# A decoder step on eight cores: new tokens' heads in two column halves of TensorE, first loads on two queues, another order of the latents

## The chip, the cores and the metric

One Trainium2 chip, all 8 cores, each running the same program on its own share of the work and talking to no other core. The metric is the device time in microseconds (us) of the slowest core. Everything is computed in 32-bit floats.

## The reference

One inference step of one layer, for a prompt of 1024 tokens (16 meta tokens go in front) and for 8 running sequences with 8 new tokens and 4096 cached positions each:

```
proj = rms_norm(x) @ w_in
u_pool, q_lat, c_kv, k_r, gate_logits = split(proj)      # 512, 384, 256, 32, 2 * 1024 columns
q = rms_norm(rope(rms_norm(q_lat) @ w_uq))               # 8 heads of 96 (64 + 32 rotary)
c = rms_norm(c_kv);  k = rms_norm([c @ w_uk, rope(k_r)]) # the latents and the keys
attn = softmax(q k^T * SCALE) over prompt, or cache + new tokens, times the values c @ w_uv
pool = (means over 2, 4, 8, 16 positions - u_pool) @ w_pool_map * pool_scale
h = x + (sigmoid(gates) * [pool, attn], summed) @ w_o
y = h + relu(rms_norm(h) @ w_ff1) ** 2 @ w_ff2
```

## The kernel before, in words

Each core owns two blocks of 64 prompt tokens and one running sequence, but computes the keys of all prompt tokens. Its tokens stand as columns of a transposed x of 1104 columns. They form nine tiles, numbered by position: tile 0 is the core's own 128 tokens, tile 1 is a narrow one of 48 rows (8 new tokens, 24 that fill, 16 meta tokens), tiles 2 to 8 are the 896 other prompt tokens. The features, 1024, are eight chunks of 128 rows, k = 0 to 7.

**The front.** SP's queue loads, in this order: the small table of column scales (cols, 12 KB), the first 336 columns of x's chunk 0 (up to the end of tile 2, 168 KB), the weights of the latents for chunk 0 (w_raw, 672 columns, 336 KB; 288 columns are for the key latents and 384 for the query latents), the rest of x's chunk 0 (768 columns, 384 KB), then for each further chunk x (552 KB) and weights (336 KB). For each part ScalarE writes a rounded copy of the scaled x (xh, line 1092) and of the key weights (wh, 1096) and squares x (1099); VectorE writes the scaled own columns (xg, 1440), what rounding left of x (xl, 1446) and of the weights (wl, 1450). TensorE then does, for each chunk: the query latents (line 550, six records: each 32-bit matmul shows as two), the own tile's latents (543 and 544), and for tiles 1 to 8 three matmuls each (line 537: xh with wh, xh with wl, xl with wh), 24 in all. Ahead of tile 1 it waits for wh, wl and the first piece of xl, in chunk 0 ahead of tile 3 for the rest of xl (721).

**The latents.** When the sums stand, VectorE scales tile after tile out of PSUM (norm_lat, 1303 to 1325). The list EVICTED gives the order; a count of finished tiles is a semaphore on which others wait by the place in that list. Between them VectorE takes the projections from PSUM (take, line 1413 for the first four). TensorE meanwhile runs project(0), project(1) and so on (line 653, weights from an eight-slot ring that SP fills); project(3) writes the PSUM bank of tile 1's latents, so it waits for norm_lat(1).

**The heads.** For each of nine places p, in the order 5, 7, 0, 1, 2, 3, 4, 6, 8 of tiles, TensorE turns the latents (578), multiplies keys out of them (keys_and_queries: lines 594 for tile 1 and 600 for the others) and, for tiles 0 and 1, the queries (614); ScalarE copies the keys (1022) and queries (1026) from PSUM to SBUF, VectorE rotates and normalises them (1368 to 1390), and TensorE turns the heads (633). Projections stand between these steps as other work. For tile 1, keys are four matmuls of 128 rows by 48 columns with 256 elements, queries six with 384: the two halves of the heads go to different PSUM columns of the same 48 partitions.

After that come the attention over the cache, the prompt's attention, the output projection and the MLP, which the change doesn't touch, save for two semaphores that are merged into others with the same order of events.

The lines that set the order in chunk 0 are these:

```
parts = [(0, 0, SOON), (0, SOON, XCOLS)] + [(k, 0, XCOLS) for k in range(1, KD)]
sp.dma_start(cols[:], A["cols"])
sp.dma_start(x_raw[:, 0, 0:SOON], A["xT"][:, 0, 0:SOON])
sp.dma_start(w_raw[:, 0, :], A["w_lat"][:, 0, :])
sp.dma_start(x_raw[:, 0, SOON:XCOLS], A["xT"][:, 0, SOON:XCOLS])
```

Of the kernel before, what the change touches and what calls it, by code (L numbers as in the profile page):

```python
# [8 lines left out]

# [13 lines left out]
P = 128  # L23
# [5 lines left out]
H = 8  # L29
# [18 lines left out]
NEG = -1e30  # L48
HQ = H * NNEW


# [30 lines left out]
ORDER = (5, 7, 0, 1, 2, 3, 4, 6, 8)  # L82
EVICTED = (5, 2, 7, 0, 3, 4, 1, 6, 8)
WIDE = XCOLS - SM_AT
# [64 lines left out]
def program(nc, A, Y):  # L149
# [108 lines left out]

             "zeroed", "ident", "warm", "gqk", "again", "index", "cleared",

# [7 lines left out]
             "wq_h", "wq_l", "qt_p", "qt_c", "qr_c", "new_p", "new_c", "s_tp", "s_tc0", "s_tc1", "s_krt", "s_krc", "s_rope", "s_ropec", "s_kn", "s_sq",  # L268
             "s_ss", "s_sum", "s_krsq", "s_krss", "s_var", "s_sd", "s_rinv", "s_scaled", "eps",
             "s_lmax", "s_lt", "s_top", "s_spread", "s_peak", "s_shift", "s_exp", "s_den", "s_ctx", "s_rden", "s_ctxn", "s_ctxt", "s_ctxc",  # L270
# [23 lines left out]
    AT_OWN, AT_NEW = ORDER.index(0), ORDER.index(1)  # L294
    SOON = TILES[2][0] + TILES[2][1]

    parts = [(0, 0, SOON), (0, SOON, XCOLS)] + [(k, 0, XCOLS) for k in range(1, KD)]
    through = lambda k: k + 2
    part_in = lambda k, a: (S["late_in"], 16) if a else (front_in[k], 32 if k else 16)
    raw_in = lambda k: (front_in[k], 32) if k else (S["cols_in"], 32)  # L300

# [53 lines left out]
    with nc.Block() as block:  # L355

        @block.sync
        def _(sp):
            sp.dma_start(cols[:], A["cols"]).then_inc(S["cols_in"], 16)

            sp.dma_start(x_raw[:, 0, 0:SOON], A["xT"][:, 0, 0:SOON]).then_inc(front_in[0], 16)
            sp.dma_start(w_raw[:, 0, :], A["w_lat"][:, 0, :]).then_inc(S["cols_in"], 16)
            sp.dma_start(x_raw[:, 0, SOON:XCOLS], A["xT"][:, 0, SOON:XCOLS]).then_inc(S["late_in"], 16)
            for k in range(1, KD):
# [37 lines left out]
        def _(pool):  # L402
# [113 lines left out]
            pool.wait_ge(S["proj"], T_UKT)  # L516
            nc.gpsimd.tensor_tensor(s_krsq[:], kr_past[:], kr_past[:], ALU.mult).then_inc(S["s_krsq"], 1)
            pool.wait_ge(S["po"], KD)
# [13 lines left out]
        def _(pe):  # L532
# [48 lines left out]
            def keys_and_queries(p):  # L581
# [20 lines left out]
                if i < 2:  # L602
                    at = 0 if i == 0 else OWN
                    pe.wait_ge(S["q_d"], 4 + NQ)
                    pe.wait_ge(S["uq_in"], 16)
                    if i == 0:
                        pe.wait_ge(S["c_n"], NT)
                    else:
                        pe.wait_ge(S["cleared"], 4)
                        pe.wait_ge(S["q_c"], 2)  # L610
                        pe.wait_ge(*copied(3))
                    for half in range(2):
                        for k in range(3):
                            last = nc.tensor.matmul(ps[0:r, 2 + half, 0:4 * QK], qlT[:, k, at:at + r],  # L614
                                                    w_uq[:, k, half * 4 * QK:(half + 1) * 4 * QK], start=k == 0, stop=k == 2)
                last.then_inc(S["qk_p"], 1)
# [87 lines left out]
            for k in range(KD):  # L704
                pe.wait_ge(*raw_in(k))
                pe.wait_ge(S["xo"], k + 1)
                query_latents(k)
                own_latents(k)
                pe.wait_ge(S["wh"], k + 1)
                pe.wait_ge(S["wl"], k + 1)  # L710
                for i in range(1, NT):
# [7 lines left out]
                    if i == 1:  # L719
                        pe.wait_ge(S["xl"], 1 if k == 0 else through(k))  # L720
                    if i == 3 and k == 0:
                        pe.wait_ge(S["xl"], 2)
                    last = latents(i, k)
# [58 lines left out]
            def scores(hd):  # L782
# [4 lines left out]
                elif hd == 1:  # L787
                    pe.wait_ge(S["again"], 1)
# [214 lines left out]
        def _(act):  # L1003
# [12 lines left out]
            def copy_keys(p):  # L1016
# [3 lines left out]
                if p >= 2:  # L1020
                    act.wait_ge(S["t_p"], turns_of(p - 2)[-1] + 1)
                nc.scalar.activation(qk[0:r, p % 2, 1, :, 0:NOPE], ps[0:r, 6, :].rearrange("p (h d) -> p h d", d=NOPE), ACT.Copy
                                     ).then_inc(S["k_c"], 1)
                if i < 2:
                    for half in range(2):
                        nc.scalar.activation(qk[0:r, p % 2, 0, 4 * half:4 * half + 4, :],
                                             ps[0:r, 2 + half, 0:4 * QK].rearrange("p (h d) -> p h d", d=QK), ACT.Copy).then_inc(S["q_c"], 1)

# [45 lines left out]
            def spread_new_queries():  # L1074
# [5 lines left out]
                for j in range(GT):  # L1080
                    nc.scalar.activation(qrz[ROPE * j:ROPE * (j + 1), j, :].rearrange("p (h q) -> p h q", h=H), qT[NOPE:QK, :, NEW_AT:QCOLS],
                                         ACT.Copy).then_inc(S["qr_c"], 1)

            act.wait_ge(S["ident"], 1)
            nc.scalar.activation(rstd_b[:, 0:1], ones[:, 0:1], ACT.Sqrt).then_inc(S["warm"], 1)
            act.wait_ge(S["cols_in"], 16)
            for n, (k, a, b) in enumerate(parts):
# [11 lines left out]
                nc.scalar.activation(sq_sum[:, a:b] if k == 0 else x_sq[:, k % 2, a:b], x_raw[:, k % XBUF, a:b], ACT.Square).then_inc(S["sq"], 1)  # L1099
            act.wait_ge(S["wq_in"], 16)  # L1100
            for half in range(2):
# [106 lines left out]
            for g in range(NG):  # L1208
                for j in range(GT):
# [13 lines left out]
                    if t == GT + 2:  # L1223
                        nc.scalar.activation(qT[0:QK, 1:H:2, OWN:NEW_AT], qT[0:QK, 1:H:2, 0:BLOCK], ACT.Copy).then_inc(S["again"], 1)
                    if j == 2 and g == NG - 1:
# [30 lines left out]
        def _(dve):  # L1256
# [292 lines left out]
            for g in range(NG):  # L1549
# [23 lines left out]
                if g == 0:  # L1573
                    dve.wait_ge(S["s_krsq"], 1)
                    nc.vector.tensor_reduce(s_krss[:], s_krsq[:], AX.X, ALU.add).then_inc(S["s_krss"], 1)
# [217 lines left out]
```

## Time and profile before

| | |
|---|---|
| runs before | 392.53, 392.53, 393.73 us, median 392.53 |
| the profiled execution | 394.21 us, span of its slowest core 392.3 us |
| spans of the eight cores | 389.9 to 392.3 us |
| granted TensorE clock | 1.000 on all cores |
| TensorE busy, slowest core | 381.0 us, 97% |
| ScalarE, VectorE, GpSimd busy | 129.8, 164.6, 42.0 us |
| read from HBM | 65.25 MB |

The span runs from a core's first to its last instruction; the execution's own time is 1.9 us more. Engines are PE (TensorE), PEld (its weight loads), ACT (ScalarE), DVE (VectorE), POOL (GpSimd), SP; a q behind the name is the engine's sequencer. L12 is line 12 of the kernel. An arrow between tiles names the written tile and then the read ones; in a row of stretches the granted clock, the share of the DMA engines and GB/s come last; an arrow behind idle time names what ended it.

### The profile page before, as it was taken

To read this page: it belongs to the slowest core of one execution; us is meant where nothing else is said; L and a number is where in the kernel's file an instruction comes from. 1 tells how busy PE (TensorE), PEld (TensorE's weight loads), DVE (VectorE), ACT (ScalarE), POOL (GpSimd) and SP (SyncE) were. 2 spreads that over 40 slices of the span, in tenths; PEclk is the share of its full clock that TensorE was granted. 3 is DMA by queue.
4 is the path that set the end of the run, shared out by engine and by line. 5 is a ranking of instruction groups with operands and counts; after the bars stand their busy time and mean duration, and the time that the engine had idled before them with its cause. 6 is when DMAs were issued, how large, how long until landed. Compare 5 with 4: busy or idle time off the path is not lost.

```text
span 392.3 us, 7286 instructions; the slowest of 8 cores (389.9 to 392.3 us)
## 1 busy us (share of the span) xinstructions
PE 381.0 (97%) x2953; PEld 361.0 (92%) x2953; DVE 164.6 (42%) x403; ACT 129.8 (33%) x287; POOL 42.0 (11%) x78
## 2 busy tenths in 40 slices
PE   3999999999999999999999999999999999999996
PEld 3899999778999999999988886899999999999996
DVE  1566686265745567666546634533000000000002
ACT  3556413247568665554452321112000000000000
POOL 1040107211734000010000000000000000000000
PEclk9999999999999999999999999999999999999999
DMA  7997189994472580000000000099889898988841
GB/s 162 313 309 219 58 224 307 323 358 141 137 114 72 136 297 2 0 2 3 1 2 0 2 0 2 0 276 309 239 282 298 271 295 272 285 290 289 272 167 58
DMA packets 20135, 66.55 MB, mean 170 GB/s; under 512 B 2484, under 2 KB 4196, under 8 KB 19972
## 3 DMA queue, kind: packets, MB, share of 16 engines
q1 hardware_dynamic: 18342, 60.63, 49.4%
q0 software_dynamic: 1760, 5.45, 5.7%
q8 instruction: 24, 0.39, 0.4%
q14 instruction: 9, 0.07, 0.1%
HBM read 65.25 MB, written 0.82 MB: 168 GB/s over the span
## 4 chain that ended last, share of the span: by engine, by line
PE 93%; DVE 3%; DMA 2%; issue 1%; ACT 1%; SPq 0%; DVEq 0%; ACTq 0%
PE ps L979 15%; PE ps L988 15%; PE ps L653 8%; PE ps L770 7%; PE ps L537 6%; PE ps L771 6%; PE ps L849 5%; PE ps L961 4%; PE ps L600 3%; PE ps L633 2%; PE ps L614 2%; PE ps L797 2%; PE ps L695 2%; PE ps L888 2%; DMA x_raw<-in_xT 2%; PE ps L856 1%
## 5 line engine op out<-in xcount | busy, mean ns | idle before, releaser
L979 PE MATMUL ps<-hg,ring 128*128 128x136 f32 x512 | 64.4, 279 | 0.0
L988 PE MATMUL ps<-z,ring 128*128 128x136 f32 x512 | 64.2, 279 | 0.0
L979 PEld LDWEIGHTS ps<-hg,ring 128*128 128x128 f32 x512 | 61.6, 190 | 0.0
L988 PEld LDWEIGHTS ps<-z,ring 128*128 128x128 f32 x512 | 61.5, 190 | 0.0
L1646 DVE SCALAR_TENSOR_TENSOR z<-ps,rstd_h 128x136 f32<-128x136 f32 x32 | 9.5, 299 | 100.3 <-PE ps L979 100.3
L1253 ACT ACTIVATE z<-z 128x136 f32<-128x136 f32 x32 | 10.0, 315 | 102.8 <-PE ps L988 101.4
L653 PE MATMUL ps<-xg,ring 128*128 128x136 f32 (+1 forms) x320 | 42.6, 286 | 0.6 <-DVE c_sm L1324 0.6
L653 PEld LDWEIGHTS ps<-xg,ring 128*128 128x128 f32 x320 | 40.3, 190 | 2.6 <-issue 1.9
L1214 ACT ACTIVATE s_sq<-ps 128x512 f32<-128x512 f32 x32 | 19.1, 597 | 25.7 <-PE ps L771 25.7
L770 PE MATMUL ps<-wqh,s_ch 128*128 128x320 f32 x64 | 22.2, 346 | 0.0
L537 PE MATMUL ps<-wh,xh 128*128 128x288 f32 x64 | 21.2, 332 | 0.9 <-DVE xl L1446 0.9
L1563 DVE TENSOR_REDUCE s_ss<-s_sq 128x8 f32<-128x512 f32 x32 | 21.6, 675 | 0.0
L849 PE MATMUL ps<-c_keys,pT 128*128 128x258 f32 x80 | 20.4, 387 | 0.0
L770 PE MATMUL ps<-wqh,s_cl 128*128 128x320 f32 x64 | 20.1, 313 | 0.0
L770 PE MATMUL ps<-wql,s_ch 128*128 128x320 f32 x64 | 19.9, 312 | 0.0
L537 PE MATMUL ps<-wl,xh 128*128 128x288 f32 x64 | 19.9, 312 | 0.0
L537 PE MATMUL ps<-wh,xl 128*128 128x288 f32 x64 | 19.8, 309 | 0.0
L771 PE MATMUL ps<-wqh,s_cl 128*128 128x256 f32 x64 | 18.0, 281 | 0.0
L771 PE MATMUL ps<-wql,s_ch 128*128 128x256 f32 x64 | 18.0, 281 | 0.0
L771 PE MATMUL ps<-wqh,s_ch 128*128 128x256 f32 x64 | 18.0, 281 | 0.0
L1378 DVE TENSOR_REDUCE st<-hsq 128x8 f32<-128x768 f32 (+2 forms) x9 | 10.1, 1127 | 15.0 <-ACT hsq L1039 15.0
L1559 DVE TENSOR_TENSOR s_sum<-ps,s_rope 128x64 f32<-128x64 f32 x32 | 7.2, 224 | 22.0 <-ACT s_sq L1214 17.0
(260 smaller groups left out, 685.9 us busy)
## 6 DMA issues: line engine op xcount, KB each, us to landing
ring<-in_stream SPq DMA_DIRECT2D x95, 512.0 KB, 5.4
x_raw<-in_xT SPq DMA_DIRECT2D x7, 552.0 KB, 7.8
w_raw<-in_w_lat SPq DMA_DIRECT2D x8, 336.0 KB, 9.2
w_uq<-in_w_uq SPq DMA_DIRECT2D x1, 1152.0 KB, 13.9
x_own<-in_xT SPq DMA_DIRECT2D x1, 544.0 KB, 7.5
wq<-in_w_uk SPq DMA_DIRECT2D x1, 512.0 KB, 11.0
wpm<-in_w_pool_map SPq DMA_DIRECT2D x1, 512.0 KB, 16.0
out_yT<-y_out SPq DMA_DIRECT2D x2, 204.0 KB, 2.0
```

The source lines that it names most:

```text
L537: last = nc.tensor.matmul(ps[:, bank, 0:KVR], x[:, k % 2, keys], w[:, k, :], start=k == 0 and n == 0 and bank in (0, 1, 4), stop=k == KD - ...
L600: last = nc.tensor.matmul(ps[:, 6, :].rearrange("p (a n) -> p a n", a=2), c[:, p % 2, rc, :], halves(w, rc), start=rc == 0 and n == 0, sto ...
L653: last = nc.tensor.matmul(ps[:, project_bank(n), SIDE:SIDE + hi - lo], slot(n)[:, k * P:(k + 1) * P], xg[:, k, lo:hi], start=k == 0, stop= ...
L770: nc.tensor.matmul(ps[:, bank, 0:KV + HQ], keys, w[:, rc, 0:KV + HQ], start=first, stop=end)
L771: last = nc.tensor.matmul(ps[:, bank + 1, 0:KV], keys, w[:, rc, KV + HQ:2 * KV + HQ], start=first, stop=end)
L849: nc.tensor.matmul(ps[:, context_bank(hd), 0:AUG], of[:, at:at + P], c_meta[:] if t == META_TILE else c_keys[:, t, 0:AUG], start=t == 0, s ...
L961: last = nc.tensor.matmul(ps[:, 5 + j % 2, 0:TOK], slot(T_O + j)[:, k * P:(k + 1) * P], merged[:, k, :], start=k == 0, stop=k == KD - 1)
L979: last = nc.tensor.matmul(ps[:, 3 + f % 3, 0:TOK], slot(w1_tile(f))[:, k * P:(k + 1) * P], hg[:, k, :], start=k == 0, stop=k == KD - 1)
L988: last = nc.tensor.matmul(ps[:, j // 3, (j % 3) * TOK:(j % 3 + 1) * TOK], slot(w2_tile(f))[:, j * P:(j + 1) * P], z2[:, f % 2, :], start=f ...
L1214: nc.scalar.activation(s_sq[:, t % 2, :].rearrange("p (a n) -> p a n", a=2), ps[:, 3 + 2 * (t % 2):5 + 2 * (t % 2), 0:KV], ACT.Square).the ...
L1378: nc.vector.tensor_reduce(st[0:r, p, 0, a:2 * H], hsq[0:r, a * QK:2 * H * QK].rearrange("p (h d) -> p h d", d=QK), AX.X, ALU.add).then_inc ...
L1563: nc.vector.tensor_reduce(s_ss[:, H * t:H * (t + 1)], s_sq[:, t % 2, :].rearrange("p (h d) -> p h d", d=NOPE), AX.X, ALU.add).then_inc(S[" ...
```

## The change

In the front, SP's queue no longer loads cols; it loads of the first weights only the 288 columns of the key latents, and the rest of x's chunk 0 in two pieces of 384 columns. ScalarE's queue loads cols and the 384 columns of the query latents, ahead of ScalarE's first activation. TensorE's query latents of chunk 0 wait for the latter alone, its own latents for the former; tiles 3 to 5 wait for the second piece of xl and tiles 6 to 8 for the third. For tile 1, the second half of the heads goes to partitions 64 to 111 instead of the same 48, and the six query matmuls alternate between the halves; ScalarE copies the keys in two instructions. In EVICTED tile 1 goes ahead of tiles 3 and 4, and VectorE's list of steps with it.

```
-EVICTED = (5, 2, 7, 0, 3, 4, 1, 6, 8)
+EVICTED = (5, 2, 7, 0, 1, 3, 4, 6, 8)
...
+    MID = TILES[5][0] + TILES[5][1]
-    parts = [(0, 0, SOON), (0, SOON, XCOLS)] + [(k, 0, XCOLS) for k in range(1, KD)]
-    through = lambda k: k + 2
+    parts = [(0, 0, SOON), (0, SOON, MID), (0, MID, XCOLS)] + [(k, 0, XCOLS) for k in range(1, KD)]
+    through = lambda k: k + 3
...
-            sp.dma_start(cols[:], A["cols"]).then_inc(S["cols_in"], 16)
             sp.dma_start(x_raw[:, 0, 0:SOON], A["xT"][:, 0, 0:SOON]).then_inc(front_in[0], 16)
-            sp.dma_start(w_raw[:, 0, :], A["w_lat"][:, 0, :]).then_inc(S["cols_in"], 16)
-            sp.dma_start(x_raw[:, 0, SOON:XCOLS], A["xT"][:, 0, SOON:XCOLS]).then_inc(S["late_in"], 16)
+            sp.dma_start(w_raw[:, 0, 0:KVR], A["w_lat"][:, 0, 0:KVR]).then_inc(S["wq_in"], 16)
+            sp.dma_start(x_raw[:, 0, SOON:MID], A["xT"][:, 0, SOON:MID]).then_inc(S["late_in"], 16)
+            sp.dma_start(x_raw[:, 0, MID:XCOLS], A["xT"][:, 0, MID:XCOLS]).then_inc(S["last_in"], 16)
...
+            act.dma_start(cols[:], A["cols"]).then_inc(S["cols_in"], 16)
+            act.dma_start(w_raw[:, 0, KVR:LAT], A["w_lat"][:, 0, KVR:LAT]).then_inc(S["w0_in"], 16)
             act.wait_ge(S["ident"], 1)
...
                         for half in range(2):
-                            last = nc.tensor.matmul(ps[0:r, 6, half * KV:(half + 1) * KV], cT1[:, rc, :], wq[:, rc, half * KV:(half + 1) * KV],
-                                                    start=rc == 0 and half == 0, stop=rc == 1, skip_group_check=True)
+                            last = nc.tensor.matmul(ps[HALF * half:HALF * half + r, 6, half * KV:(half + 1) * KV], cT1[:, rc, :],
+                                                    wq[:, rc, half * KV:(half + 1) * KV], start=rc == 0, stop=rc == 1, skip_group_check=True)
...
-                    for half in range(2):
-                        for k in range(3):
-                            last = nc.tensor.matmul(ps[0:r, 2 + half, 0:4 * QK], qlT[:, k, at:at + r],
+                    for half, k in itertools.product(range(2), range(3)) if i == 0 else ((n % 2, n // 2) for n in range(6)):
+                        to = HALF * half * i
+                        last = nc.tensor.matmul(ps[to:to + r, 2 + half, 0:4 * QK], qlT[:, k, at:at + r],
...
+                    nc.scalar.activation(qk[0:r, p % 2, 1, 0:4, 0:NOPE], keys[0:r, 0:4], ACT.Copy)
+                    nc.scalar.activation(qk[0:r, p % 2, 1, 4:H, 0:NOPE], keys[HALF:HALF + r, 4:H], ACT.Copy).then_inc(S["k_c"], 1)
...
             low_turned(0)
+            take(1)
+            norm_lat(1)
             norm_lat(3)
             norm_lat(4)
             deviation_of_latents()
-            take(1)
-            norm_lat(1)
             norm_lat(6)
```

## Rows read from the trace of the kernel before

**Rows 1.** Spans and granted clocks of three of the cores:

```profile
core 0: 392.3 us, clock 1.000
...
core 3: 390.6 us, clock 1.000
...
core 7: 392.1 us, clock 1.000
```

**Rows 2.** A wait of PE on core 0: us in total, times, longest:

```profile
PE ps L653 <- DVE c_sm L1324: 0.6, 1, 0.6
```

**Rows 3.** Stretches of core 0: length, busy us of PE, PEld, DVE, ACT, POOL, ...:

```profile
6.00:10.00 4.00, 3.76 (x16) 3.76 (x16) 0.46 (x1) 1.65 (x3) 0.00 (x0) 1.00 0.94 246
...
17.00:25.00 8.00, 8.00 (x65) 8.00 (x64) 5.98 (x8) 4.16 (x6) 2.09 (x4) 1.00 1.02 313
```

**Rows 4.** The timeline of core 0, first 16 us: start, duration, instruction, idle before:

```profile
0.75 1.28 ACT L1085 ACT_TABLE_LOAD   x1 [0.75 <-PEq L1766]
...
1.67 0.43 SPq L362 DMA_DIRECT2D w_raw<-in_w_lat  x1
...
4.99 0.44 ACT L1092 ACTIVATE xh<-x_raw,cols 128x176 fp32r<-128x176 f32 x1 [2.74 <-DMA x_raw<-in_xT]
...
6.24 1.73 PE L550 MATMUL ps<-xg,w_raw 128*128 128x136 f32 x6 [6.24 <-DMA w_raw<-in_w_lat]
...
11.27 0.61 PE L537 MATMUL ps<-wh,xh 128*128 128x288 f32 x1 [0.90 <-DVE xl L1446]
...
12.21 1.08 ACT L1092 ACTIVATE xh<-x_raw,cols 128x944 fp32r<-128x944 f32 x1 [1.38 <-DMA w_raw<-in_w_lat]
...
14.45 0.45 DVE L1450 TENSOR_TENSOR wl<-w_raw,wh 128x288 fp32r<-128x288 f32 x1
...
15.28 0.32 PE L537 MATMUL ps<-wl,xh 128*128 128x288 f32 x1
```

**Rows 5.** The timeline of core 3, first 16 us, four of its rows:

```profile
7.07 1.73 PE L550 MATMUL ps<-xg,w_raw 128*128 128x136 f32 x6 [7.07 <-DMA w_raw<-in_w_lat]
...
12.39 0.29 PE L537 MATMUL ps<-wh,xh 128*128 128x288 f32 x1
...
14.11 0.45 DVE L1450 TENSOR_TENSOR wl<-w_raw,wh 128x288 fp32r<-128x288 f32 x1
...
15.06 0.40 PE L537 MATMUL ps<-wh,xh 128*128 128x288 f32 x1
```

**Rows 6.** The timeline of core 4, TensorE's wait inside chunk 0:

```profile
10.70 0.40 PE L537 MATMUL ps<-wh,xh 128*128 128x288 f32 x1 [0.54 <-DVE xl L1446]
...
10.94 0.29 PE L537 MATMUL ps<-wl,xh 128*128 128x288 f32 x1
```

**Rows 7.** The chain that ended last, core 0: start, duration, pieces of matmuls:

```profile
83.28 1.86 PE ps L594 x8
85.14 3.87 PE ps L614 x12
...
202.13 1.46 PE ps L856 x12
...
235.89 7.06 PE ps L888 x64
```

**Rows 8.** The same chain, VectorE's steps ahead of project(3):

```profile
54.88 0.85 DVE c_keys L1324 x2
...
55.80 0.50 DVE u_line L1413 x5
56.30 0.43 DVE c_sm L1324
```

**Rows 9.** The timeline of core 0 around tile 1's heads:

```profile
89.05 0.59 ACT L1022 ACTIVATE qk<-ps 48x512 f32<-48x512 f32 x1 [3.96 <-PE ps L614]
...
95.87 1.75 DVE L1390 TENSOR_TENSOR qk<-qk,st 48x1536 f32<-48x1536 f32 x1
...
98.06 0.95 PE L633 MATMUL ps<-ident,qk 48*96 48x48 f32 x16
```

More of the change, by code:

```diff
@@ L8 @@
 from contextlib import ExitStack
+import itertools
 import numpy as np
@@ L49 @@
 HQ = H * NNEW
+HALF = P // 2
 BLOCK = SEQ // (2 * CORES)
@@ L257, in program @@
     names = ("wq_in", "uq_in", "cols_in", "late_in", "tables_in", "xo_in", "wpm_in", "prefix_in", "mask_in", "kr_in", "stored", "y_stored",
-             "zeroed", "ident", "warm", "gqk", "again", "index", "cleared",
+             "zeroed", "ident", "warm", "gqk", "w0_in", "index", "cleared",
              "xh", "wh", "sq", "xo", "xl", "wl", "sq_sum", "x_used", "lat_p", "q_a", "q_d",
@@ L268, in program @@
              "wq_h", "wq_l", "qt_p", "qt_c", "qr_c", "new_p", "new_c", "s_tp", "s_tc0", "s_tc1", "s_krt", "s_krc", "s_rope", "s_ropec", "s_kn", "s_sq",
-             "s_ss", "s_sum", "s_krsq", "s_krss", "s_var", "s_sd", "s_rinv", "s_scaled", "eps",
+             "s_ss", "s_sum", "last_in", "s_krss", "s_var", "s_sd", "s_rinv", "s_scaled", "eps",
              "s_lmax", "s_lt", "s_top", "s_spread", "s_peak", "s_shift", "s_exp", "s_den", "s_ctx", "s_rden", "s_ctxn", "s_ctxt", "s_ctxc",
@@ L295, in program @@
     SOON = TILES[2][0] + TILES[2][1]
-    parts = [(0, 0, SOON), (0, SOON, XCOLS)] + [(k, 0, XCOLS) for k in range(1, KD)]
-    through = lambda k: k + 2
-    part_in = lambda k, a: (S["late_in"], 16) if a else (front_in[k], 32 if k else 16)
-    raw_in = lambda k: (front_in[k], 32) if k else (S["cols_in"], 32)
+    MID = TILES[5][0] + TILES[5][1]
+    parts = [(0, 0, SOON), (0, SOON, MID), (0, MID, XCOLS)] + [(k, 0, XCOLS) for k in range(1, KD)]
+    through = lambda k: k + 3
+    part_in = lambda k, a: (S["late_in" if a == SOON else "last_in"], 16) if a else (front_in[k], 32 if k else 16)
+    raw_in = lambda k: (front_in[k], 32) if k else (S["wq_in"], 16)
     found = {name: n + 1 for n, name in enumerate(("vx", "vb", "rx", "ev", "mm", "mv", "ss_bn", "ss0", "v", "rb", "tot", "sd"))}
@@ L516, in _ @@
             pool.wait_ge(S["proj"], T_UKT)
-            nc.gpsimd.tensor_tensor(s_krsq[:], kr_past[:], kr_past[:], ALU.mult).then_inc(S["s_krsq"], 1)
+            nc.gpsimd.tensor_tensor(s_krsq[:], kr_past[:], kr_past[:], ALU.mult).then_inc(S["ones"], 1)
             pool.wait_ge(S["po"], KD)
@@ L611, in keys_and_queries @@
                         pe.wait_ge(*copied(3))
-                    for half in range(2):
-                        for k in range(3):
-                            last = nc.tensor.matmul(ps[0:r, 2 + half, 0:4 * QK], qlT[:, k, at:at + r],
-                                                    w_uq[:, k, half * 4 * QK:(half + 1) * 4 * QK], start=k == 0, stop=k == 2)
+                    for half, k in itertools.product(range(2), range(3)) if i == 0 else ((n % 2, n // 2) for n in range(6)):
+                        to = HALF * half * i
+                        last = nc.tensor.matmul(ps[to:to + r, 2 + half, 0:4 * QK], qlT[:, k, at:at + r],
+                                                w_uq[:, k, half * 4 * QK:(half + 1) * 4 * QK], start=k == 0, stop=k == 2)
                 last.then_inc(S["qk_p"], 1)
@@ L704, in _ @@
             for k in range(KD):
-                pe.wait_ge(*raw_in(k))
+                if k == 0:
+                    pe.wait_ge(S["w0_in"], 16)
+                else:
+                    pe.wait_ge(*raw_in(k))
                 pe.wait_ge(S["xo"], k + 1)
                 query_latents(k)
+                if k == 0:
+                    pe.wait_ge(*raw_in(k))
                 own_latents(k)
@@ L720, in _ @@
                         pe.wait_ge(S["xl"], 1 if k == 0 else through(k))
-                    if i == 3 and k == 0:
-                        pe.wait_ge(S["xl"], 2)
+                    if i in (3, 6) and k == 0:
+                        pe.wait_ge(S["xl"], i // 3 + 1)
                     last = latents(i, k)
@@ L787, in scores @@
                 elif hd == 1:
-                    pe.wait_ge(S["again"], 1)
+                    pe.wait_ge(S["meta_c"], 2)
                     pe.wait_ge(S["s_sq"], NPAGE - 1)
@@ L1021, in copy_keys @@
                     act.wait_ge(S["t_p"], turns_of(p - 2)[-1] + 1)
-                nc.scalar.activation(qk[0:r, p % 2, 1, :, 0:NOPE], ps[0:r, 6, :].rearrange("p (h d) -> p h d", d=NOPE), ACT.Copy
-                                     ).then_inc(S["k_c"], 1)
+                keys = ps[:, 6, :].rearrange("p (h d) -> p h d", d=NOPE)
+                if i == 1:
+                    nc.scalar.activation(qk[0:r, p % 2, 1, 0:4, 0:NOPE], keys[0:r, 0:4], ACT.Copy)
+                    nc.scalar.activation(qk[0:r, p % 2, 1, 4:H, 0:NOPE], keys[HALF:HALF + r, 4:H], ACT.Copy).then_inc(S["k_c"], 1)
+                else:
+                    nc.scalar.activation(qk[0:r, p % 2, 1, :, 0:NOPE], keys[0:r], ACT.Copy).then_inc(S["k_c"], 1)
                 if i < 2:
                     for half in range(2):
+                        to = HALF * half * i
                         nc.scalar.activation(qk[0:r, p % 2, 0, 4 * half:4 * half + 4, :],
-                                             ps[0:r, 2 + half, 0:4 * QK].rearrange("p (h d) -> p h d", d=QK), ACT.Copy).then_inc(S["q_c"], 1)
+                                             ps[to:to + r, 2 + half, 0:4 * QK].rearrange("p (h d) -> p h d", d=QK), ACT.Copy).then_inc(S["q_c"], 1)
             def square_heads(p):
@@ L1099, in _ @@
                 nc.scalar.activation(sq_sum[:, a:b] if k == 0 else x_sq[:, k % 2, a:b], x_raw[:, k % XBUF, a:b], ACT.Square).then_inc(S["sq"], 1)
-            act.wait_ge(S["wq_in"], 16)
+            act.wait_ge(S["wq_in"], 32)
             for half in range(2):
@@ L1223, in _ @@
                     if t == GT + 2:
-                        nc.scalar.activation(qT[0:QK, 1:H:2, OWN:NEW_AT], qT[0:QK, 1:H:2, 0:BLOCK], ACT.Copy).then_inc(S["again"], 1)
+                        nc.scalar.activation(qT[0:QK, 1:H:2, OWN:NEW_AT], qT[0:QK, 1:H:2, 0:BLOCK], ACT.Copy).then_inc(S["meta_c"], 1)
                     if j == 2 and g == NG - 1:
@@ L1573, in _ @@
                 if g == 0:
-                    dve.wait_ge(S["s_krsq"], 1)
+                    dve.wait_ge(S["ones"], 3)
                     nc.vector.tensor_reduce(s_krss[:], s_krsq[:], AX.X, ALU.add).then_inc(S["s_krss"], 1)
```

## The prediction

> **What bounds the kernel now.** The page comes first: TensorE is busy for 381.0 of 392.3 us, so a microsecond counts only where TensorE would otherwise wait or work. The list of cores comes next, since the slowest of eight is the metric: cores 0 and 7 stand 1.5 to 1.7 us above core 3, the slowest of the other six [rows 1]. The profiled execution took 394.21 us; without those two late cores it would be 394.21 - 1.7 = 392.5, which is the median of the runs, 392.53. So I take core 3's span, 390.6, plus 1.9 around it, as the ordinary run, and the late cores as something that some executions have.
>
> Then the waits of TensorE: on core 0 it waits for the first weights, for the rest of xl in chunk 0 (both below), 0.6 us for tile 1's latents (c_sm) ahead of project(3) [rows 2], and hardly again. Every later end shifts with what happens before it.
>
> The stretches show why the front is worth reading by core. The granted clock reads 1.00 throughout, but the pace has two levels: 16 matmuls in 3.76 busy us at first, 0.24 each, and 65 in 8.00 later, 0.12 each [rows 3]; these are TensorE's 1.2 and 2.4 GHz. On core 0 TensorE starts at 6.24, waits 0.9 us until 11.27 and shows the short records only from 15.28 [rows 4]; core 3 starts later, at 7.07, does not wait, and has them at 12.39 [rows 5]. Core 0 loses its 1.7 us here: a wait at the low level, and a late rise.
>
> The last thing to see is chunk 1. On core 3 wl of chunk 1 is done at 14.11 + 0.45 = 14.56 and TensorE begins that chunk's latents at 15.06; on core 0 x and weights of chunk 1 are there at 12.21 and wl at 14.90 [rows 4, 5]. From 15.06 on core 3 has 390.6 - 15.06 = 375.5 us to go. For core 0 the same remainder puts the beginning at 392.3 - 375.5 = 16.8.
>
> **The front.** Removed from SP's queue: cols and the 384 columns of query weights. Added there: one more piece of x. So four issues stand ahead of x's chunk 1 as before, and with the same bytes in all; its data can come earlier only because the transfer engines get more to do at first: the first two issue times now bring 168 + 144 KB from SP and 12 + 192 KB from ScalarE, 516 KB, where they brought 12 + 168 KB. No row shows an issue on ScalarE's queue. The nearest is SP's, 0.43 [rows 4]: two of them in front of the table load end it at about 0.75 + 0.86 + 1.28 = 2.9, and ScalarE sits idle for 2.74 us until 4.99, so 0.86 is hidden. The bounds are 0 and twice the 2.74, since beyond that xh itself is late.
>
> The first matmul used to have 12 + 168 + 336 = 516 KB in front of it and now needs 372 KB, with at most the 144 KB of key weights beside them, and both its parts are issued 0.45 earlier, by one issue of SP; I estimate a start at about 5.5 on core 0's scale, between 5.8 (the issue time alone) and 5.0. What follows it is covered at first: wh and wl of chunk 0 need 0.9 us after the weights, TensorE's own and query latents take longer. The second piece of xl holds half of the old rest, with 192 KB less in front of it, so xl of tiles 3 to 5 should be ready between 8.4 and 9.4, where TensorE arrives at about 9.2; the third piece is needed only 2.2 us later. Core 0's wait of 0.9 should be gone or nearly so. The extra piece costs ScalarE and VectorE a few tenths more each, in front of the 1.38 us for which ScalarE is idle before chunk 1 [rows 4].
>
> But the start is not what the sum gets. Core 3 needed 15.06 - 7.07 = 8.0 us from its first matmul to chunk 1; from 5.5 that is 13.5, and wl of chunk 1 was not there before 14.56, or 14.90 on core 0. **TensorE will get a new wait** of about 1 us for wl of chunk 1 (line 1450), and chunk 1 begins when the data allow it. I take 0.4 us off core 0's 14.90 for the better filled transfer engines: 14.5 on the slowest core, 0.56 less than core 3 now. Its bounds are 14.9 (nothing earlier) and 13.5 (TensorE alone decides). Behind the waiting matmuls only TensorE's own queue stands; SP's loads of chunk 4 wait for chunk 0's xl, which is not later.
>
> **Side by side.** Tile 1's keys take 8 records in 1.86 us, 0.2325 each, its queries 12 in 3.87, 0.3225 each, one behind the other: 5.73 us on the path [rows 7]. The kernel already has matmuls of 64 columns that alternate between the two halves of the columns: line 856 does 12 records of 258 elements in 1.46 us, 0.122 each, and line 888 64 records of 256 elements in 7.06, 0.110 each [rows 7]. Against 0.2325 for 256 elements that is a factor of 0.52 for a short run and 0.47 for a long one. With 0.52 the 5.73 become 2.98, 2.75 less. By counting, where the first and last records of a run have no partner (5 times 0.2325 and 7 times 0.3225, 3.42), it is 2.31 less. I take 2.5; the bounds are 0, if 48 columns do not pair as 64 do, and 3.0, the long run's factor on all.
>
> The Trainium skill says in "TensorEngine Tiling (Array Packing)", section "Key Properties", that changing the tiling mode drains TensorE. Before line 856 the chain shows no such gap as a piece; by the rule the change would gain less only if the 48-column matmuls did not already run in that mode, and no run here shows whether they do. With a drain at each end of, as an estimate, one pace of 0.23 it would gain 0.5 less, 389.3.
>
> Who is late next? The turned heads of tile 1 (line 633, at 98.06) need the normalised rows of line 1390, done at 95.87 + 1.75 = 97.62 [rows 9]. That chain hangs on the end of the queries as TensorE's own way there does, so both move up together; it has 0.44 us to spare. ScalarE's keys in two instructions instead of one at 0.59 cost at most an instruction's fixed part: from 176 columns in 0.44 to 944 in 1.08 [rows 4] that part is 0.29. So 0.15 is left, and I cost it at nothing; without that cover it would be up to 0.3.
>
> **The order.** c_sm is done at 56.30 + 0.43 = 56.73, behind the two tiles of 0.85 and take(1) of 0.50 [rows 8]. In the new order it comes at about 54.88 + 0.50 + 0.43 = 55.8, and TensorE, whose wait of 0.6 ended 0.14 after it, is free at 56.23. The wait goes whole, 0.6, with nearly 0.3 to spare. Tiles 3 and 4 are then 0.93 later in VectorE's list; their PSUM banks and rows are next touched by the queries of tile 0 and by places 5 and 6 of the heads, many projections later. VectorE's next steps come no later, as the list has the same work in it. The bounds are 0.5 and 0.6.
>
> **The sum.** 14.5 + 375.5 - 2.5 - 0.6 = 386.9 for the slowest core, with 1.9 around it 388.8 us. Against the profiled execution, 394.21, that is 1.7 (late cores) + 0.6 (front) + 2.5 + 0.6 = 5.4 less; against the median 3.7 less.
>
> **The rivals.**
> (1) The pairs do not overlap: 48 columns may not count as half the array. For it: no row shows 48. Against it: the second half starts at partition 64, as in line 888. Time 388.8 + 2.5 = 391.3. Chance 0.07.
> (2) ScalarE's queue brings the weights no earlier, because the table load goes first (1.28 us) or its issues are slow, and a core still rises late. Core 0's 16.8 less its wait of 0.9 is 15.9; 15.9 + 375.5 - 3.1 + 1.9 = 390.2. For it: the load starts at 0.75 and nothing shows where it stands with DMA issues ahead. Chance 0.15.
> (3) The data of chunk 1 come a full 1.4 us earlier than on core 0 and TensorE alone decides, 13.5: 387.8. Against it: the bytes are the same. Chance 0.12.
> (4) **The other side.** The new wait ahead of chunk 1 costs TensorE its clock. On core 0 a wait of 0.9 at the low level was followed by a late rise, and its low stretch was 6.24 to 15.0, 8.8 us, which costs half of that, 4.4: 388.8 + 4.4 = 393.2, slower than before. It decides from a low stretch of 7.4 us, where the 3.7 us are eaten. Against it: on core 4 a wait of 0.54 at the high level left the records short, 0.29 [rows 6], and so did the 0.6 ahead of project(3). But neither is 1 us. Chance 0.05.
>
> **How the numbers follow.** The forecast of 388.8 has 0.61. Its terms reach from 388.8 - 0.5 (pairs) - 0.6 (front) to 388.8 + 0.4 (front) + 0.5 (pairs). With (2) and (3) the range is 387.6 to 390.6; left out are (1), (4) and small tails, under 2 in 10. A measurement of this kernel can tell about 0.3%, 1.2 us: faster than 391.35 are the forecast, (2), (3) and half of (1), 0.91; (4) stands mostly within it and lies beyond 393.7 if the low stretch is longer than core 0's, so 0.06 for the same and 0.03 for slower.
>
> **What would show it.** Right: line 594 in 1.0 to 1.2 us and line 614's twelve of 48 columns in 2.0 to 2.3; no wait for c_sm; TensorE's first matmul a good half microsecond earlier; a new wait for wl of chunk 1, with short records behind it; spans of the cores closer together. Wrong: 48-column records at 0.23 each, a first matmul not before 6.2, or long records (0.44) after 14 us on any core.

## The result and the profile after

The changed kernel takes 388.56 us (median of four runs); the kernel before, beside it, 393.0. In one of the four, of 412.13 us, two cores of one die ran at a lower clock; such runs are left out of the ratios and of all that is compared below, and the other three took 388.37 to 388.59. The ratio is 0.9884, with a 95% interval of 0.9859 to 0.9908. The forecast was 388.8. The profiled execution took 388.59 us, 5.62 less than the one of before. The eight cores now stand together, where two of before stood 1.5 to 1.7 us above core 3 [rows 1]:

```profile
core 0: 386.7 us, clock 1.000
core 1: 386.4 us, clock 0.999
core 2: 386.7 us, clock 1.000
```

Core 6, another with 386.7, is the one shown from here on. The list of TensorE's waits holds no c_sm any more [rows 2]; new in it are wl (line 1467 now) and a gate of VectorE (line 1422):

```profile
PE ps L553 <- DMA w_raw<-in_w_lat: 5.3, 1, 5.3
PE ps L540 <- DVE wl L1467: 0.7, 1, 0.7
PE ps L657 <- DVE gate_a L1422: 0.2, 1, 0.2
```

The timeline of the front, to be held against that of before [rows 4, 5]:

```profile
0.75 0.40 ACTq L1099 DMA_DIRECT2D cols<-in_cols  x1
...
1.18 0.47 ACTq L1100 DMA_DIRECT2D w_raw<-in_w_lat  x1
...
1.68 1.28 ACT L1102 ACT_TABLE_LOAD   x1 [1.68 <-PEq L1783]
...
5.28 1.73 PE L553 MATMUL ps<-xg,w_raw 128*128 128x136 f32 x6 [5.28 <-DMA w_raw<-in_w_lat]
...
11.33 1.08 ACT L1109 ACTIVATE xh<-x_raw,cols 128x944 fp32r<-128x944 f32 x1 [2.12 <-DMA w_raw<-in_w_lat]
...
13.56 0.45 DVE L1467 TENSOR_TENSOR wl<-w_raw,wh 128x288 fp32r<-128x288 f32 x1
...
14.12 0.37 PE L540 MATMUL ps<-wh,xh 128*128 128x288 f32 x1 [0.66 <-DVE wl L1467]
14.32 0.29 PE L540 MATMUL ps<-wl,xh 128*128 128x288 f32 x1
```

Both issues of ScalarE's queue go ahead of its table load. The first matmul starts at 5.28, not 6.24 or 7.07; chunk 1's data land at 11.33 instead of 12.21; TensorE waits for wl, and the records behind that wait are short, 0.29. No core waits inside chunk 0 any more.

The chain of waits around tile 1's heads [rows 7, 9]:

```profile
79.84 1.00 PE ps L598 x8
80.84 1.94 PE ps L618 x12
82.78 2.05 PE ps L657 x16
...
90.11 0.21 ACT st L1060
...
90.34 0.26 DVE st L1404
...
90.62 1.76 DVE qk L1407
...
92.43 0.57 PE ps L637 x8
```

Keys and queries take 1.00 + 1.94 = 2.94 us, 2.79 less than the 5.73 of before. But the chain now leaves TensorE between the queries and the turned heads: ScalarE's root and VectorE's normalising stand on it. From the end of the queries to the turned heads it is 92.43 - 82.78 = 9.65 us; before it was 98.06 - (85.14 + 3.87) = 9.05. So 0.60 us is given back. The same stretch on the other engines, from the timeline:

```profile
82.82 0.38 ACT L1033 ACTIVATE qk<-ps 48x256 f32<-48x256 f32 x1 [1.18 <-PE ps L618]
83.21 0.38 ACT L1034 ACTIVATE qk<-ps 48x256 f32<-48x256 f32 x1
83.62 1.00 ACT L1040 ACTIVATE qk<-ps 48x384 f32<-48x384 f32 x2
...
84.40 0.48 POOL L481 TENSOR_TENSOR u_tmp<-u_line 128x183 f32<-128x183 f32 x1 [5.03 <-DVE dT L1444]
...
84.65 0.52 DVE L1385 TENSOR_TENSOR rt<-qk,rope 48x256 f32<-48x256 f32 x1 [0.22 <-ACT qk L1040]
...
84.96 0.55 POOL L481 TENSOR_TENSOR u_tmp<-u_tmp 128x181 f32<-128x181 f32 x1
...
85.09 0.57 DVE L1386 TENSOR_TENSOR rt<-qk,rope 48x128 f32<-48x128 f32 x1
...
85.58 0.27 DVE L1387 TENSOR_TENSOR rt<-qk,rope 48x128 f32<-48x128 f32 x1
```

The same steps before the change, on core 0:

```profile
88.41 0.49 POOL L478 TENSOR_TENSOR u_tmp<-u_tmp 128x181 f32<-128x181 f32 x1
...
89.54 0.84 ACT L1026 ACTIVATE qk<-ps 48x384 f32<-48x384 f32 x2
90.42 0.42 DVE L1368 TENSOR_TENSOR rt<-qk,rope 48x256 f32<-48x256 f32 x1 [2.54 <-ACT qk L1026]
90.76 0.28 DVE L1369 TENSOR_TENSOR rt<-qk,rope 48x128 f32<-48x128 f32 x1
```

Two things are to be seen. The copies of keys and queries take 82.82 to 84.62, and the rotation begins 84.65 - 82.78 = 1.87 us behind the queries; before it was 1.41 (90.42 - 89.01). And the second step of the rotation takes 0.57 us where the third, of the same shape, takes 0.27: the slow steps are those that run beside GpSimd's windows (line 481, before 478), the last of which ended at 88.90 before the change, 1.5 us ahead of the rotation. That the two belong together is so far only a reading.

To see where the 5.62 us went, the span is cut at two points: the first record of chunk 2's latents and tile 1's turned heads. On the slowest cores of the two profiles the first part shrank from 20.99 to 18.43 (2.56 less), the second from 77.07 to 74.00 (3.07 less); the third is 294.2 and 294.3. Of the 2.56, 1.58 is the lateness of core 0: on core 3 of before that record stands at 19.41. The second part, called the stretch below, is the same on all eight cores of a profile within 0.03 us.

### The profile page after: what moved, and what is told of

The parts are those of the page before. It is cut to its first block, busy times and chain, and to the rows that moved or that the text cites. A ratio compares the mean times of both kernels' runs of the same rounds, so it can differ in the third digit from the quotient of the medians.

```text
span 386.7 us, 7293 instructions; the slowest of 8 cores (386.4 to 386.7 us)
## 1 busy us (share of the span) xinstructions
PE 376.9 (97%) x2953; PEld 358.5 (93%) x2953; DVE 165.0 (43%) x404; ACT 130.5 (34%) x290; POOL 42.1 (11%) x78
## 4 chain that ended last, share of the span: by engine, by line
PE 94%; DMA 2%; DVE 2%; SPq 1%; ACT 0%; issue 0%; DVEq 0%; ACTq 0%
PE ps L988 15%; PE ps L997 15%; PE ps L657 10%; PE ps L779 7%; PE ps L780 6%; PE ps L540 6%; PE ps L858 6%; PE ps L970 4%; PE ps L604 3%; PE ps L637 2%; DMA w_raw<-in_w_lat 2%; PE ps L806 2%; PE ps L699 2%; PE ps L897 2%; PE ps L865 2%; PE ps L618 2%
```

## The experiments

Times are medians. A kernel that ran only once has the time of its profiled execution.

**One part alone.** Three kernels each take one part of the change into the kernel before: the two halves of the array, the order of the latents, the front.

```
e1_pairs:  + ps[HALF * half:HALF * half + r, 6, ...]   + ps[to:to + r, 2 + half, ...], alternating, two copies of the keys
e2_order:  + EVICTED = (5, 2, 7, 0, 1, 3, 4, 6, 8)     + take(1), norm_lat(1) ahead of norm_lat(3)
e3_front:  + act.dma_start(cols), act.dma_start(w_raw[:, 0, KVR:LAT])   + parts = [(0, 0, SOON), (0, SOON, MID), (0, MID, XCOLS)] + ...
```

Expected of e1_pairs: 

> The kernel before with the side-by-side heads of tile 1 alone. Theory (the pairs bring 2.8 us and a new lateness of the turned heads takes 0.5 of it back): keys 1.0 us, queries 1.9, and TensorE again waits some 0.2 us ahead of a projection and of the turned heads of tile 1; spans of undisturbed cores 2.3 us under before, 387.6 to 388.3, and the wait of 0.6 for c_sm still there. Rival (the 0.5 belongs to the front or the order): no such wait and 2.8 us less.

Expected of e2_order: 

> The kernel before with the new order of the latents alone. Theory: the wait for c_sm (0.6 us) is gone and spans fall by 0.6 us, nothing else moves. Rival (tiles 3 and 4 or the projections are late in its place): another wait of TensorE between 50 and 75 us and less than 0.3 us gained.

Expected of e3_front: 

> The kernel before with the new front alone (two queues, three pieces of chunk 0). Theory: first matmul at 4.5 to 6.3 us, chunk 1's latents at 14.0 to 14.4 on every core after a wait of 0.5 to 1 us for wl, no core late: spans 389.4 to 389.8, so 0.9 under core 3 of before and 2.5 under its late cores, 391.5 us in the runs. Rival (late cores still occur): a core above 390.5.

Measured, beside 392.4 us of the kernel before (median of sixteen runs):

| | time, us | ratio, 95% interval | the stretch, from chunk 2's latents to tile 1's turned heads |
|---|---|---|---|
| before | 392.4 | | 20.99 to 98.06: 77.07 |
| e1_pairs | 390.0 | 0.9912 (0.9886 to 0.9939) | 18.89 to 93.79: 74.90 |
| e2_order | 391.49 | 0.9978 (0.9959 to 0.9996) | 19.08 to 95.26: 76.18 |
| e3_front | 391.7 | 0.9964 (0.9947 to 0.9982) | 18.32 to 95.40: 77.08 |

The parts add up: 2.4 + 0.9 + 0.7 = 4.0 us, which from 392.4 gives 388.4. As times these figures are loose: by the medians e1_pairs and e3_front would have ratios of 0.994 and 0.998, at the edge of their intervals, and five of the sixteen runs of before, and three of the ten of e2_order, have a late core. In none of e3_front's eight runs is a core late; its profiled spans are 389.3 to 389.7, close to what was expected, and seven of its cores wait 0.2 to 0.9 us for wl. The stretch is sharper: in it the halves save 2.17, the order 0.89 and the front nothing, together 3.06, where the whole change saves 3.07. In e1_pairs the chain shows the same two pieces as the whole change, and the list of waits has both the old wait and the new one, so the gate's lateness comes with the halves and not with the order:

```profile
PE ps L656 <- DVE c_sm L1332: 0.6, 1, 0.6
...
PE ps L656 <- DVE gate_a L1413: 0.2, 1, 0.2
```

What the order is worth is 0.89 and not the 0.6 of the list of waits. Three rows show why, two of the kernel before and one of the changed one; they are TensorE's work on project(2) and project(3):

```profile
53.78 2.45 PE L653 MATMUL ps<-xg,ring 128*128 128x168 f32 x16
56.87 2.52 PE L653 MATMUL ps<-xg,ring 128*128 128x168 f32 x16 [0.64 <-DVE c_sm L1324]
```

```profile
51.22 4.73 PE L657 MATMUL ps<-xg,ring 128*128 128x168 f32 x32
```

Back to back the 32 records take 4.73; apart they take 2.45 + 2.52 = 4.97, since the modelled end of the last record lies behind its start by more than the distance from one record to the next, and idle time is only counted from there. The wait costs 0.64 + 0.24 = 0.88.

**The front: the queue and the pieces.** Both kernels are the changed one with one thing undone: all first loads on SP's queue, or the rest of x's chunk 0 in one piece.

```
e4_one_queue:
-            act.dma_start(cols[:], ...)
-            act.dma_start(w_raw[:, 0, KVR:LAT], ...)
+            sp.dma_start(cols[:], ...)
+            sp.dma_start(w_raw[:, 0, KVR:LAT], ...)
e5_two_pieces:
-    parts = [(0, 0, SOON), (0, SOON, MID), (0, MID, XCOLS)] + ...
+    parts = [(0, 0, SOON), (0, SOON, XCOLS)] + ...
```

Expected of e4_one_queue: 

> The changed kernel with all first loads on SP's queue (cols, x, query weights, key weights, then x in two more pieces). Theory (the second queue fills the transfer engines earlier, which also brings chunk 1 earlier): first matmul 0.5 to 1 us later than with two queues, chunk 1's data 0.4 to 0.7 later, since one more issue stands ahead of them, and spans 0.4 to 0.7 us longer, 387.0 to 387.4. Rival (bytes alone decide when chunk 1 is there): first matmul later, spans within 0.2 of 386.7.

Expected of e5_two_pieces: 

> The changed kernel with the rest of x's chunk 0 in one piece again, ScalarE's queue kept. Theory (with the second queue the start is earlier, so the rest in one piece comes too late for it): TensorE waits 0.5 to 1.2 us for xl ahead of tile 3 of chunk 0 on most cores, some cores rise to the high level only after 13 us, and their spans grow by 0.5 to 1.7 us. Rival (the wait only takes the place of the one ahead of chunk 1): spans within 0.2 us of 386.7.

With one queue: 389.82 us in its one run, spans 386.6 to 387.9, the first matmul at 5.6 to 6.0 on every core (4.5 to 6.3 with two queues), no wait in chunk 0, the wait for wl on seven cores. Chunk 1's data land at 11.38 to 12.80 on the eight cores, at 12.80 on core 4, the slowest; in the changed kernel they do at 10.99 to 11.40. The medians of the eight are 0.6 us apart, those of the spans 0.55, as expected. But this kernel also has six issues ahead of chunk 1 on SP's queue, where the changed one has four (the expectation counts one more, it is two), so queue and number of issues are not told apart. Together they are worth about half a microsecond, 1.2 us on the slowest core; one run does not say it closer.

With two pieces: 389.51 us in one run, spans 386.2 to 387.6. Every core waits again for xl inside chunk 0, 0.3 to 1.7 us, and then hardly for wl: the one wait stands for the other, and seven cores end within 0.5 us of where the changed kernel does. The eighth is core 5:

```profile
10.02 0.61 PE L539 MATMUL ps<-wh,xh 128*128 128x288 f32 x1 [1.46 <-DVE xl L1462]
10.43 0.44 PE L539 MATMUL ps<-wl,xh 128*128 128x288 f32 x1
...
13.55 0.36 PE L539 MATMUL ps<-wh,xl 128*128 128x288 f32 x1
13.74 0.29 PE L539 MATMUL ps<-wh,xh 128*128 128x288 f32 x1
```

Its records are long behind the wait and turn short only at 13.74; this is the picture of core 0 of before [rows 4]. On the cores whose records were already short when they waited nothing came of it, and on two others, cores 1 and 4, the records were long (0.44) up to waits of 0.30 and 0.86 us and short right behind them. So the pieces save little in the ordinary run; they take away the wait at the low level. The count of runs agrees: among 42 runs with the old front (the kernel before, e1_pairs, e2_order) 9 have a core 1.3 us or more above the median of the eight; among 26 with both queues and three pieces, none. It takes queue and pieces together, since each of the two kernels with one of them undone ran once, with its slowest core 0.75 (one queue) and 1.1 us (two pieces) above the median; that it is the pieces is argued, not shown.

**The alternation.** The changed kernel with all queries of one half ahead of the other's.

```
-                    for half, k in itertools.product(range(2), range(3)) if i == 0 else ((n % 2, n // 2) for n in range(6)):
+                    for half, k in itertools.product(range(2), range(3)):
```

Expected: 

> The changed kernel with the queries of tile 1 in the two halves of the columns, but all three matmuls of the first half ahead of those of the second. Theory (a record overlaps only with a neighbour in the other half): 12 records in 3.5 to 3.7 us instead of 1.94, spans 1.2 to 1.7 us longer. Rival (where the outputs stand is enough, TensorE looks ahead): 1.9 to 2.3 us and the same span.

Measured: 388.89 us in one run. The chain:

```profile
80.03 1.00 PE ps L598 x8
81.03 2.63 PE ps L618 x12
```

Queries that do not alternate take 2.63 us, not the 3.87 of before and not 3.5 to 3.7: the second half's matmuls overlap with the first's, and by more than the one pair of neighbours in different halves. How far the overlap reaches was not tried. Of the 0.69 us lost here only 0.29 is lost in the stretch (74.29 against 74.00): the queries end later and the rotation hardly meets GpSimd any more (its steps take 0.42 and 0.20 on the chain), so the turned heads follow after 9.24 us and not 9.65.

**What gives back the 0.6 us.** In the first kernel GpSimd's windows of that time wait until the rotation is done. In the second the keys' copies start when the keys are made.

```
e7_pool_later:
+                if n == 1:
+                    pool.wait_ge(S["q_r"], 2)
e10_keys_early:
+                    last.then_inc(S["qs_p"], 1)
-                act.wait_ge(S["qk_p"], p + 1)
+                act.wait_ge(S["qs_p"] if i == 1 else S["qk_p"], 2 if i == 1 else p + 1)
...
+                    act.wait_ge(S["qk_p"], p + 1)
```

Expected of e7_pool_later: 

> The changed kernel with GpSimd's window sums of channel group 1 behind VectorE's rotation of tile 1's queries. Theory (GpSimd at work slows VectorE's rotation, 0.57 against 0.28 us for the second step, and this is most of the lateness of tile 1's heads): the rotation's steps are 0.43, 0.28, 0.28, 0.42 again, TensorE's waits at 90 to 93 us shrink from 0.23 and 0.26 to 0.1 or less, spans 0.2 to 0.4 us shorter. Rival (the two copies of the keys on ScalarE are the lateness): the steps get shorter but the waits stay within 0.1.

Expected of e10_keys_early: 

> The changed kernel, but ScalarE copies the two halves of tile 1's keys as soon as the keys are made, while the queries are still being multiplied. Theory: those two copies, 0.78 us with their gap, stand on the way from the end of the queries to the rotation; taken out of it, the rotation starts when VectorE is done with the gate ahead of it, 0.22 us earlier and not 0.78, and the way from the end of the queries to tile 1's turned heads shrinks from 9.65 to about 9.43 us; time 388.3 to 388.4. Rival: the copies lie beside other work, as the prediction had it, and the way stays at 9.65.

With the later windows, 388.48 us in one run; the wait for the gate is gone on all cores. The timeline of its core 4, where the queries end at 81.27 + 2.10 = 83.37:

```profile
85.24 0.42 DVE L1387 TENSOR_TENSOR rt<-qk,rope 48x256 f32<-48x256 f32 x1 [0.21 <-ACT qk L1042]
85.59 0.28 DVE L1388 TENSOR_TENSOR rt<-qk,rope 48x128 f32<-48x128 f32 x1
...
86.66 0.49 POOL L483 TENSOR_TENSOR u_tmp<-u_line 128x183 f32<-128x183 f32 x1 [6.68 <-DVE qk L1391]
...
92.64 0.96 PE L639 MATMUL ps<-ident,qk 48*96 48x48 f32 x16
```

The steps are back at 0.42 and 0.28, and the way is 92.64 - 83.37 = 9.27: 0.38 of the 0.60 was the meeting with GpSimd. This one is shown: nothing else was changed, and the stretch is 73.61 on all eight cores, 0.39 less. The time does not show it, since core 4 reached chunk 2's latents only at 19.03. The Trainium skill states it as a rule ("SBUF — State Buffer", section "Who interferes with whom"): a VectorE instruction with two inputs from SBUF contends with a GpSimd instruction that reads SBUF, and the order of issue decides which of the two is held up. The rotation reads qk and the table of angles, both in SBUF, and the trace agrees: its second step takes 0.57 beside GpSimd, 0.28 without. In the changed kernel GpSimd's first window starts ahead of the rotation and keeps its 0.48, and the rotation's first step takes 0.52 instead of 0.42; below, the step starts first and keeps its 0.41, and the window takes 0.71.

With the early copies, 388.47 us in one run, core 5, where the queries end at 80.78 + 2.10 = 82.88:

```profile
81.67 0.36 ACT L1034 ACTIVATE qk<-ps 48x256 f32<-48x256 f32 x1
82.04 0.38 ACT L1035 ACTIVATE qk<-ps 48x256 f32<-48x256 f32 x1
...
84.26 0.29 DVE L1424 TENSOR_TENSOR gate_p<-ps,rstd_b 128x136 f32<-128x136 f32 x1
84.47 0.41 DVE L1387 TENSOR_TENSOR rt<-qk,rope 48x256 f32<-48x256 f32 x1
84.52 0.71 POOL L481 TENSOR_TENSOR u_tmp<-u_line 128x183 f32<-128x183 f32 x1 [5.04 <-DVE dT L1446]
...
84.80 0.57 DVE L1388 TENSOR_TENSOR rt<-qk,rope 48x128 f32<-48x128 f32 x1
...
85.61 0.60 DVE L1391 TENSOR_TENSOR qk<-rt 48x256 f32<-48x256 f32 x1
...
92.33 0.96 PE L638 MATMUL ps<-ident,qk 48*96 48x48 f32 x16
```

The copies lie beside the queries now, 0.78 us leave the path, and the way shrinks by 0.20, to 9.45. The rotation starts 1.59 us behind the queries and not 1.87, without idle time right behind VectorE's gate, which is the next to be late; 0.08 of the 0.28 is lost again, as its last step now runs beside GpSimd and takes 0.60 instead of 0.42. The copies were on the path, though not with their whole length.

**Chunk 1.** The changed kernel, but ScalarE and VectorE handle chunk 1 in two pieces, square it at the end, and tiles 3 to 8 wait for the second.

```
-    parts = [...] + [(k, 0, XCOLS) for k in range(1, KD)]
+    parts = [..., (1, 0, SOON), (1, SOON, XCOLS)] + [(k, 0, XCOLS) for k in range(2, KD)]
...
+                    if i == 3 and k == 1:
+                        pe.wait_ge(S["xl"], 5)
```

Expected: 

> The changed kernel with chunk 1 handled in two pieces by ScalarE and VectorE (the first 336 columns and wh, wl ahead of the rest, the square of both at the end), the loads as they are. Theory (the new wait ahead of chunk 1 is the chain from its data through xh and xl to wl): wl 1.2 us earlier, TensorE waits under 0.2 us ahead of chunk 1, spans 0.5 to 0.8 us shorter, 386.0, 387.8 us in the runs. Rival (the data themselves are late, or chunk 2 is next): the wait moves to tile 3 of chunk 1 or to chunk 2 and spans stay within 0.2 us.

Measured: 388.43 us, 0.9888 (0.9856 to 0.9921) of the kernel before, hardly under the changed kernel's 388.56. The wait for wl is gone on every core; chunk 2's latents start at 17.5 to 18.2 and not at 18.1 to 18.5. But the stretch grows from 74.00 to 74.22, on every core, whether its chunk 2 starts early or late. In VectorE's first two steps on the statistics, which stand one behind the other in the kernel, there is now a gap: on core 7 the second starts 0.46 us behind the first (44.43 and 44.89), on core 6 of the changed kernel 0.09 (44.64 and 44.73). The profile names nothing that VectorE waits for in it, and the same gap is there in both kernels of the next part, which have chunk 1 in two pieces too. So 0.22 of the gain is given back there; why the gap comes stays open.

**All together.** The first of these kernels has the later windows and chunk 1 in two pieces, the second the early copies too.

```
e9_pool_chunk1: e7_pool_later + e8_chunk1
e11_all:        e7_pool_later + e8_chunk1 + e10_keys_early
```

Expected of e9_pool_chunk1: 

> The changed kernel with both cures: GpSimd's first window of tile 1's time waits for VectorE's rotation, and chunk 1 is handled in two pieces. Theory: they act at different places and add up. From the second chunk's latents to tile 1's turned heads the changed kernel takes 74.00 us, the first cure alone took 73.61, the second alone 74.22, so both 73.83; from the turned heads to the end 294.1; the second chunk's latents start at 17.5 to 18.2, so that spans are 385.4 to 386.1 and the time is about 387.9 us. Rival: what GpSimd does later than before is late for somebody else once the front is earlier (channels or windows waited for by a later step), so that only one of the gains is left: 388.4.

Expected of e11_all: 

> The changed kernel with the early copies of the keys, the later windows of GpSimd and chunk 1 in two pieces. Theory: with GpSimd out of the way and the copies early, the way from the queries' end to tile 1's turned heads is bound by TensorE's own work again, 9.1 us as in the kernel before, 0.15 less than with GpSimd's change alone; spans 385.2 to 386.0, time about 387.8 us. Rival: VectorE's remaining steps hold it at 9.27, and the time is that of the kernel without the early copies.

Measured, beside 392.27 us of the kernel before: 387.9 us, ratio 0.9893 (0.9877 to 0.9910), and 387.76 us, 0.9885 (0.9868 to 0.9901). In e9_pool_chunk1 the stretch is 73.84 (core 1, 17.97 to 91.81), as the two cures add up (73.61 + 0.22). In e11_all, on core 3:

```profile
80.67 2.10 PE L622 MATMUL ps<-w_uq,qlT 128*48 128x384 f32 x12
...
89.88 2.01 PE L661 MATMUL ps<-xg,ring 128*128 128x136 f32 x16
91.83 0.95 PE L641 MATMUL ps<-ident,qk 48*96 48x48 f32 x16
```

From 82.77 to 91.83 it is 9.06 us, TensorE's own work with no wait in it, as before the change (9.05). So the 0.60 is accounted for: 0.38 from the meeting with GpSimd and 0.21, from 9.27 to 9.06, from the copies. This is the fastest version here, 0.8 us below the changed kernel's 388.56. The two did not run side by side, and their ratios to the kernel before are alike (0.9885 and 0.9884), though no run of before beside e11_all had a late core; but their slowest spans, 385.9 and 386.7, differ by as much, and 0.39 of it is in the stretch, 73.61 against 74.00. Between e9_pool_chunk1 and e11_all the intervals overlap.

## Why the prediction was right, and where not

The forecast of 386.9 for the slowest core met 386.7, but three of its terms were off by 0.3 to 0.4 us: the front and the order gave more (0.38 and 0.29), the pairs less (0.33). That the total is off by 0.2 only is in part luck, as these errors have both signs.

**The pairs, 2.5 taken.** The mechanism was right: 48 columns overlap as 64 do, and rival (1) falls. The gross gain was 2.79, close to the 2.75 that line 856's factor gave; the counting without partners, by which I went below it, is not how the array behaves, as the kernel without alternation shows. Then 0.60 was given back, and 2.17 (e1_pairs) was left.

**"I cost it at nothing": the step that failed.** The prediction let VectorE's chain move up with TensorE's and gave ScalarE's extra copy 0.29 of its 0.44 us of slack. Measured, the chain got 0.98 longer. The rotation starts 0.46 later behind the queries: the keys' two copies hold ScalarE 0.31 longer (0.80 until the queries' copies start, not 0.49), close to the 0.29, and the queries' copies take 1.00 instead of 0.84, for which the prediction had no term. The rotation's four steps take 1.66 instead of 1.27 us, and what follows 0.13 more. Less the slack of 0.44 that is 0.54, against 0.60 read. So the largest term, 0.39, was missing as a whole: moved up by 2.8 us, the rotation meets GpSimd's windows, which hang on VectorE's deviations and did not move up with the queries. The second window started 0.60 ahead of the queries' end before (88.41 and 89.01) and starts 2.18 behind it now (84.96 and 82.78).

The Trainium skill warns of the copies ("TensorEngine Tiling (Array Packing)", section "PSUM Bottleneck"): tiling speeds up TensorE and not the copies out of PSUM, which may become the bottleneck after a fourfold speed-up. The trace agrees already at a factor of two: from 82.82 to 84.62, between the queries and the rotation, it is all copies. The Trainium skill also says there, in the section "Key Properties", that a change of tiling mode drains TensorE; with the prediction's estimate for that the time would have been 389.3. In the trace the pieces of the chain join without a gap, 79.84 + 1.00 = 80.84 and 80.84 + 1.94 = 82.78; whether the mode changes there at all no run shows.

**The order, 0.6 taken.** The wait went whole and nothing took its place, as forecast; the size was off. It was worth 0.89, because the list of waits counts from modelled ends.

**The front.** The new wait for wl is there, 0.7 to 0.9 us on cores 0, 2, 5 and 6, and it sets when chunk 1's latents begin: 14.00 to 14.18 there, against 14.5 taken and 15.06 on core 3 before. The other four cores do not wait and begin at 13.79 to 13.94. The term that was too small is the 0.4 for the better filled transfer engines: on core 0 chunk 1's data come at 11.40 instead of 12.21, 0.8 earlier. The first matmul came on six cores at 4.5 to 5.7, near the estimate of 5.5; core 3 had it at 6.34, past the 6.2 that was named as a sign of being wrong, and lost nothing by it (its chunk 1 begins at 13.94, without a wait); the 0.86 of issues in front of the table load was 0.93 (its start moved from 0.75 to 1.68) and hidden.

**The late cores, 1.7.** That they are something that some executions have was right. The reading of core 0 is supported and not shown: the count of runs, and core 5 of the kernel with two pieces, point to the wait at the low level. In the profiles of before, e1_pairs, e2_order and e5_two_pieces seven waits inside chunk 0 have long records on both sides. Behind those of 0.54, 0.90 and 1.46 us the records stayed long for 3.7 to 4.0 us more, behind the four of 0.24 to 0.35 us for 0.6 to 1.4. But core 4 of e5_two_pieces waited 0.86 us behind long records and had short ones right after it. What makes one core rise late and not another with a wait as long stays open.

**Rival (4), the other side.** It falls: at the high level cores 2 and 5 waited 0.6 and 1.0 us for xg and then 0.9 for wl, and their records stayed at 0.29. Rival (2) falls with the queue's early issues. Rival (3) falls for the slowest cores: the data came 0.8 of its 1.4 us earlier, and TensorE alone decides only on the four cores without a wait.

## What to carry to other kernels

When work of one engine shrinks on the path, set beside each other what the other engines do from its old end and from its new end: work that hangs on something else does not move with it, and two steps that never met can meet. Read the price of a wait from start to start of the records around it, not from the idle time alone. Prove a sum by its parts, each alone: here the total was right to 0.2 us with three terms off by 0.3 to 0.4 that partly cancelled.

## What was not expected of the hardware

- A VectorE step of 0.28 us took 0.57 beside GpSimd, with both reading SBUF; ScalarE's two copies of the queries took 1.00 us beside GpSimd's first window and 0.99 without it. With the early copies GpSimd paid too: its first window took 0.71 us instead of 0.48.
- Twelve records into two halves of the columns took 1.94 us in turn and 2.63 us one half behind the other, 3.87 in one half: the overlap does not need strict alternation.
- Waits of 1.4 and 1.7 us (cores 2 and 6 of the kernel with two pieces) were followed by short records where these had been short before. Behind long records, one of 1.46 on core 5 was followed by long records for 3.7 us more, and one of 0.86 on core 4 by short ones.
